# Shift, sums, centring and full tiles of the norms divided anew among the engines

### What is the reference?

```python
def layer_norm(x, g, b=None):
    xf = x.astype(jnp.float32)
    mu = jnp.mean(xf, axis=-1, keepdims=True)
    xc = xf - mu
    var = jnp.mean(xc * xc, axis=-1, keepdims=True)
    y = xc * lax.rsqrt(var + LN_EPS) * g.astype(jnp.float32)
    if b is not None:
        y = y + b.astype(jnp.float32)
    return y.astype(x.dtype)
...
    for layer in range(DEPTH):
        j = layer // 2
        if layer % 2 == 0:
            m = even_mixer(x, ev_w_in[j], ev_w_uk[j], ev_w_uv[j], ev_b_f[j], ev_w_o[j], rel_bias)
        else:
            m = odd_mixer(x, od_w_in[j], od_sgu_g[j], od_sgu_w[j], od_sgu_b[j], od_conv_w[j], od_w_o[j])
        x = layer_norm(ALPHA * x + m, ln_g[layer, 0], ln_b[layer, 0])
        f = conv_ffn(x, ffn_w_up[layer], ffn_conv_w[layer], ffn_w_down[layer])
        x = layer_norm(ALPHA * x + f, ln_g[layer, 1], ln_b[layer, 1])
...
        hx = modulate(rmsnorm(x, g_norm1[l]), mx[0], mx[1])
...
        x = x + mx[2] * (jnp.concatenate([att_x, hg_x], axis=-1) @ w_out[l])
        x = x + mx[5] * swiglu(modulate(rmsnorm(x, g_norm2[l]), mx[3], mx[4]), w_gu[l], w_down[l])
...
    return rmsnorm(x, g_final)
```

### Which lines change?

In `Residual`, the shift of a tile is taken off before its result is added to it (scaled by `-KD / ALPHA`, as the addition multiplies `x` by `ALPHA`), the squares follow their own tile's addition instead of the one after it, and the last tile enters the mean by a matmul of its own instead of through `zsum`. The table for Ln is loaded ahead of the last square, and the last split of the next stage's weights moves from `Residual` into `Norm`. In `Norm`, ACT copies the mean from PSUM to `mean_kept` in SBUF, DVE centres the first four tiles and POOL the other four, and the full tiles are made by POOL (even ones) and ACT (odd ones). The RMS norm behind the fourth layer norm squares `yt` with gain and shift applied on the fly, instead of reading the full tiles. The numbers of matmuls that only keep PE's clock up change as well.

```diff
+        mean_kept = ht[:, 0, :]
...
             def scalar(self, act):
                 self.first_high(act)
-                nt = RAW // self.per
                 def chunk(i, j, ahead):
+                    t = j // self.per
+                    if isinstance(i, int) and i * RAW + j == self.w.n - 1:
+                        load_table(ACT.Ln)
+                        self.square(act, i, t)
+                        return
                     self.high(act, i, j, ahead)
                     if j % self.per == self.per - 1:
-                        t = j // self.per
-                        if not (isinstance(i, int) and i * nt + t == 0):
-                            self.square(act, i, t - 1)
+                        if not isinstance(i, int) or i or t >= self.begun:
+                            self.square(act, i, t)
+                        elif t == self.begun - 1:
+                            for n in range(self.begun):
+                                self.square(act, 0, n)
                 self.after_tiles(act, chunk)
-                self.square(act, self.w.n // RAW, -1)
...
-                def take_off(i, r):
-
-                    t = i * nt + r
-                    x, b = xT[:, t, :], r % 2
+                def take_off(i, r, scale):
                     dve.wait_ge(nm["mean"], self.c["mean"] + 1)
-                    dve.wait_ge(acc_free[b], i * (nt // 2) + (self.f0[b] + r // 2 + 2))
-                    nc.vector.scalar_tensor_tensor(x, bank[6][:, :], -float(KD), x, ALU.mult, ALU.add).then_inc(nm["off"], 1)
-                    dve.wait_ge(nm["off"], i * nt + (self.c["off"] + r + 1))
+                    x = xT[:, i * nt + r, :]
+                    nc.vector.scalar_tensor_tensor(x, bank[6][:, :], scale, x, ALU.mult, ALU.add).then_inc(nm["off"], 1)
+                def add_tile(i, r):
+                    self.written(dve, (i, r))
                     dve.wait_ge(s_zsum, i * nt + (self.c["zsum"] + r + 1))
-                    nc.vector.tensor_tensor(zsum[:, :], zsum[:, :], x, ALU.add).then_inc(s_zsum, 1)
+                    nc.vector.tensor_tensor(zsum[:, :], zsum[:, :], xT[:, i * nt + r, :], ALU.add).then_inc(s_zsum, 1)
...
                 def chunk(i, j, ahead):
-                    b = self.bank_of(j)
+                    b, r = self.bank_of(j), j // self.per
+                    first = isinstance(i, int) and i * nt + r < self.begun
                     if self.mods:
                         self.mods.sum_both(dve, i, j)
-                    if j % self.per == self.per - 1:
-                        t0 = j // self.per
-                        x = xT[:, i * nt + t0, :]
-                        self.finished(dve, i, j)
+                    if j % self.per < self.per - 1:
+                        self.low(dve, i, j, ahead)
+                        return
+                    x = xT[:, i * nt + r, :]
+                    if not first:
+                        add_square(i, r - 1)
                         if self.gate is None:
-                            ins = nc.vector.scalar_tensor_tensor(x, x, ALPHA, bank[b][:, :], ALU.mult, ALU.add)
-                        else:
-                            ins = nc.vector.scalar_tensor_tensor(x, bank[b][:, :], modT[:, i * nt + (self.gate + t0), 0:1], x,
-                                                                 ALU.mult, ALU.add)
-                        self.emptied(ins, j)
-                        if isinstance(i, int) and i * RAW + j == self.w.n - 1:
-                            return
-                        self.low(dve, i, j, ahead)
-                        if self.gate is None and not (isinstance(i, int) and i * nt + t0 < 1):
-                            take_off(i, t0 - 1)
-                        if not (isinstance(i, int) and i * nt + t0 < 2):
-                            add_square(i, t0 - 2)
+                            take_off(i, r, -KD / ALPHA)
+                            dve.wait_ge(nm["off"], i * nt + (self.c["off"] + r + 1))
+                    self.finished(dve, i, j)
+                    if self.gate is None:
+                        ins = nc.vector.scalar_tensor_tensor(x, x, ALPHA, bank[b][:, :], ALU.mult, ALU.add)
                     else:
-                        self.low(dve, i, j, ahead)
+                        ins = nc.vector.scalar_tensor_tensor(x, bank[b][:, :], modT[:, i * nt + (self.gate + r), 0:1], x,
+                                                             ALU.mult, ALU.add)
+                    self.emptied(ins, j)
+                    if isinstance(i, int) and i * RAW + j == self.w.n - 1:
+                        return
+                    self.low(dve, i, j, ahead)
+                    if first and r == self.begun - 1:
+                        for n in range(self.begun):
+                            if self.gate is None:
+                                dve.wait_ge(acc_free[n % 2], self.f0[n % 2] + n // 2 + 2)
+                                take_off(0, n, -float(KD))
+                        for n in range(self.begun):
+                            if self.gate is None:
+                                add_tile(0, n)
+                            if n:
+                                add_square(0, n - 1)
+                    elif not first and self.gate is None:
+                        add_tile(i, r)
                 self.after_tiles(dve, chunk)
-                i = self.w.n // RAW
-                if self.gate is None:
-                    take_off(i, -2)
-                    take_off(i, -1)
-                for r in (-3, -2, -1):
-                    add_square(i, r)
+                add_square(self.w.n // RAW, -1)
...
+            def last_high(self, act):
+                self.high(act, 0, self.w.n - 1, False)
+            def last_low(self, dve):
                 self.low(dve, 0, self.w.n - 1, False)
...
+                    keep_clock(pe, 18)
                 if self.c["rstd"]:
                     pe.wait_ge(nm["rstd"], self.c["rstd"])
+                if self.kind == "ln":
+                    pe.wait_ge(s_zsum, self.zsum)
+                    pe.wait_ge(nm["off"], self.before.c["off"] + KD)
+                    nc.tensor.matmul(bank[6][:, :], mean_of[:, :], zsum[:, :], start=True, stop=False)
+                    self.before.last_written(pe)
+                    nc.tensor.matmul(bank[6][:, :], mean_of[:, :], self.x[:, KD - 1, :], start=False, stop=True).then_inc(nm["mean"], 1)
+                elif self.before:
+                    keep_clock(pe, 8)
                 if self.c["var"] and not self.source:
                     pe.wait_ge(nm["var"], self.c["var"])
                 if not self.source:
                     pe.wait_ge(nm["zsq"], self.zsq)
                     nc.tensor.matmul(bank[7][:, :], mean_of[:, :], zsq[:, :], start=True, stop=True).then_inc(nm["sum"], 1)
                     if self.right:
-                        keep_clock(pe, 20)
+                        keep_clock(pe, 16)
...
             def scalar(self, act):
-                load_table(ACT.Ln)
                 if self.source:
+                    load_table(ACT.Ln)
                     for t in range(KD):
-                        act.wait_ge(*self.source(t))
+                        act.wait_ge(nm["y"], self.source.at("y", t))
                         if t >= 2:
                             act.wait_ge(nm["sum"], self.at("sum", t - 2))
-                        nc.scalar.activation(sq[:, t % 2, 0:self.n], self.x[:, t, :], ACT.Square).then_inc(nm["sq"], 1)
+                        nc.scalar.activation(sq[:, t % 2, 0:self.n], yt[:, t % 3, 0:self.n], ACT.Square, bias=self.source.shift(t),
+                                             scale=self.source.gain(t)).then_inc(nm["sq"], 1)
+                        if t % 2:
+                            self.source.full(act, t)
                 e, r = A["place"]["eps"] + self.eps, rstd[:, 0:self.n]
                 if self.kind == "ln":
                     act.wait_ge(nm["mean"], self.at("mean", 0))
                     nc.scalar.activation(r, bank[6][:, :], ACT.Square).then_inc(nm["mean_sq"], 1)
+                    nc.scalar.activation(mean_kept, bank[6][:, :], ACT.Copy).then_inc(nm["mean_sq"], 1)
+                    self.before.last_high(act)
                     act.wait_ge(nm["var"], self.at("var", 0))
                     var = r
                 else:
+                    if self.before:
+                        self.before.last_high(act)
                     act.wait_ge(nm["sum"], self.summed())
                     var = bank[7][:, 0:self.n]
                 nc.scalar.activation(r, var, ACT.Ln, bias=cols[:, e:e + 1]).then_inc(nm["rstd"], 1)
@@ -1266,54 +1312,78 @@
                 if self.right:
                     for t in range(KD):
                         act.wait_ge(nm["y"], self.at("y", t))
+                        if t % 2:
+                            self.full(act, t)
```

(100 more changed lines are left out.)

### What did one profiled run look like?

One profiled execution on the slowest core, in us unless ns is written; L12 is line 12 of the kernel. 1 busy time (PEld: TensorE's weight loads), 2 busy tenths in 40 slices (PEclk: granted clock), 3 DMA queues, 4 the chain that ended last, 5 costly groups with the idle time before them and its releaser, 6 DMA issues. The chain is left out here.

```text
span 2261.0 us, 27321 instructions
## 1 busy us (share of the span) xinstructions
PE 2092.5 (93%) x9710; PEld 1658.7 (73%) x9710; DVE 1238.9 (55%) x1922; ACT 901.8 (40%) x1396; POOL 317.4 (14%) x404
## 2 busy tenths in 40 slices
PE   8999889999999899999999978779787998999997
PEld 6666547888888677778888847768665677888885
DVE  3666437788667646755654354555555534333333
ACT  4433543444422444344442244455447534232222
POOL 0033311100000211000000023544430002000000
PEclk9999899999999999999999989899898999999998
DMA  5211002566544322223333212100110022323321
GB/s 186 77 52 38 1 29 66 177 193 190 160 157 155 102 84 84 75 77 100 93 101 110 95 38 66 38 28 29 47 30 28 1 75 66 101 94 93 120 90 50
DMA packets 52628, 191.84 MB, mean 85 GB/s; under 512 B 5792, under 2 KB 8512, under 8 KB 52288
## 3 DMA queue, kind: packets, MB, share of 16 engines
q1 hardware_dynamic: 44672, 163.07, 22.8%
q0 software_dynamic: 7344, 27.27, 4.0%
q10 hardware_dynamic: 528, 0.40, 0.1%
HBM read 187.05 MB, written 3.67 MB: 84 GB/s over the span
## 5 line engine op out<-in xcount | busy, mean ns | idle before, releaser
L196 PE MATMUL psum<-xH,w_hi 128*128 128x512 f32 x1800 | 730.0, 406 | 38.4 <-DVE xL L1305 22.9
L196 PE MATMUL psum<-xL,w_hi 128*128 128x512 f32 x1800 | 712.0, 396 | 0.0
L196 PE MATMUL psum<-xH,w_lo 128*128 128x512 f32 x1800 | 711.6, 395 | 0.0
L166 DVE TENSOR_TENSOR w_lo<-w_raw,w_hi 128x1024 fp32r<-128x1024 f32 (+1 forms) x273 | 355.9, 1304 | 384.7 <-ACT w_hi L160 384.5
L160 ACT ACTIVATE w_hi<-w_raw 128x1024 fp32r<-128x1024 f32 (+1 forms) x273 | 303.4, 1111 | 396.1 <-PE psum L196 393.7
L196 PEld LDWEIGHTS psum<-xH,w_hi 128*128 128x128 f32 x1800 | 344.9, 192 | 138.9 <-DVE xL L1305 36.9
L196 PEld LDWEIGHTS psum<-xH,w_lo 128*128 128x128 f32 x1800 | 344.4, 191 | 74.5
L196 PEld LDWEIGHTS psum<-xL,w_hi 128*128 128x128 f32 x1800 | 345.0, 192 | 70.6 <-issue 3.1
L196 PE MATMUL psum<-hidH,w_hi 128*128 128x512 f32 x528 | 206.2, 391 | 0.0
L196 PE MATMUL psum<-hidH,w_lo 128*128 128x512 f32 x528 | 205.4, 389 | 0.0
L196 PE MATMUL psum<-hidL,w_hi 128*128 128x512 f32 x528 | 205.4, 389 | 0.0
(11 more groups left out here) (314 smaller groups left out, 2543.2 us busy)
## 6 DMA issues: line engine op xcount, KB each, us to landing
w_raw<-in_up SPq DMA_DIRECT2D x132, 512.0 KB, 3.5
w_raw<-in_down SPq DMA_DIRECT2D x48, 704.0 KB, 4.1
mod_raw<-in_mod POOLq DMA_DIRECT2D x48, 512.0 KB, 3.9
w_raw<-in_sb_in SPq DMA_DIRECT2D x26, 512.0 KB, 3.5
w_raw<-in_ev_in SPq DMA_DIRECT2D x23, 512.0 KB, 3.6
w_raw<-in_od_in SPq DMA_DIRECT2D x20, 512.0 KB, 3.5
w_raw<-in_ev_out SPq DMA_DIRECT2D x8, 512.0 KB, 3.6
w_raw<-in_od_out SPq DMA_DIRECT2D x8, 512.0 KB, 3.5
```

The costliest lines, as they stand in the source:

```text
L166: nc.vector.tensor_tensor(w_lo[:, s % SPLIT, 0:w.cols], raw[:, s, 0:w.cols], w_hi[:, s % SPLIT, 0:w.cols].bitcast(F32), ALU.subtract).then ...
L196: mm = nc.tensor.matmul(acc, a[:, slot % SPLIT, cut], b[:, k0 + k, :], start=start and n == 0, stop=stop and n == 2)
```

### What were the times without the change?

| | before |
|---|---|
| time, median of 3 runs | 2260.85 us (2259.45 to 2264.09) |
| profiled execution: its own time | 2262.61 us |
| profiled execution: span | 2261.0 us |
| PE busy, share of the span | 2092.5 us, 93% |
| DVE busy | 1238.9 us, 55% |
| ACT busy | 901.8 us, 40% |
| POOL busy | 317.4 us, 14% |
| mean granted PE clock | 0.964 of full speed |

### Faster or slower?

New time over old: 0.9954, so close to no change.

| | before | after |
|---|---|---|
| time, median of 6 runs | 2260.8 us (2259.45 to 2264.76) | 2251.75 us (2249.92 to 2253.41) |
| ratio to before | 1 | 0.9954, 95% interval 0.9944 to 0.9964 |
| profiled execution: its own time, span | 2262.61 us, 2261.0 us | 2249.92 us, 2248.3 us |

The kernel is faster by 0.46%, some 9 to 10 us, less than half of the forecast 23.5 us and 1.75 us above the forecast range. The profiled execution after is the fastest of its six, so the spans differ by more than the medians, 12.7 us.

A forecast was written before the change was run, and what follows sets the result against it. PE was taken to wait for the norms' chains where the change acts; gains of 10.5 us (three layer norms), 8, 3.5 and 1.5 us sum to 23.5 us, giving 2237 us, range 2225 to 2250 with 8 chances in 10.

The forecast's parts named there:

- PE waits for the norm's chain, not the other way: Between the last addition to xT and the next stage's first product, PE's useful work stops for 14.0 us.
- The root comes about 3.3 us sooner: On the norm's chain, fewer shift passes, tile sums and additions of squares bring the reciprocal root about 3.3 us sooner.
- POOL's four centrings take about 6 us and hold the first product's gain to 2.5 us, 3.5 us with the faster tiles, in each of three layer norms: Three layer norms: POOL centres four tiles before its first full tile; 3.5 us gained in each, 10.5 in all.
- POOL and DVE slowing each other in SBUF: Strongest way to a slower kernel: later first products, about 1 us lost at each of seven norms, 2268 us; slower: 0.03.
- The fourth layer norm with its RMS norm gives 8 us, 6 of them from squaring y at once: Root to next Ln, 13.2 us before: squaring from y saves about 6 us, faster tiles behind it some 2 more.
- 3.5 us in the RMS norm after the third mixer, 1.5 us in the final norm: Last two RMS norms: gains of 3.5 and 1.5 us, the final one from two additions of squares less.
- ACT making half of the full tiles speeds the tiles up: In norms, POOL no longer paces every tile at 1.24 us plus waiting; layer norm gain rises from 2.5 to 3.5 us.

### Why the gain was real, and less than half of the forecast

The kernel became faster because the norms' chains are shorter: the reciprocal root of each layer norm ends 3.4 to 3.8 us sooner after the last addition to `xT`, that of the last two RMS norms 1.0 and 1.8 us sooner. With the old centring and POOL making all full tiles again, so with the earlier shift, sums and squares, the squares from `y`, the moved table load and split and the new filler counts left of the change, the kernel took 0.9953 of the time before (0.9937 to 0.9968), and the whole change 0.9954 (0.9944 to 0.9964): the new division of centring and full tiles added nothing on balance. No run takes the parts that were left from one another. The cause of the missing gain is DVE's centring from the SBUF copy of the mean beside POOL's: 1,534 ns a pass, so that the first scaled tile started 3.1 us behind the root instead of 0.2 us, in four layer norms. With the one operand of DVE's four passes read from PSUM instead, the kernel took 2239.48 us, 0.9900 of before (0.9884 to 0.9915), and the passes 680 ns. With POOL centring nothing and DVE all eight tiles from the copy, the passes took 684 ns: it is the two engines together that made them slow. That kernel took 0.9944 of before (0.9929 to 0.9959), as POOL's first full tile was then held by DVE's passes from SBUF, 2.34 us; with all eight read from PSUM that tile took 0.77 us and the kernel 0.9931 (0.9917 to 0.9945).

Point by point:

- *PE waits for the norm's chain, not the other way.* Right: PE's first product came 14.0 us after the last addition began, and comes 12.6 us after it now (first layer norm).
- *The root comes about 3.3 us sooner.* Right: 10.2 to 10.6 us after the last addition became 6.8 to 6.9 us.
- *POOL's four centrings take about 6 us and hold the first product's gain to 2.5 us, 3.5 us with the faster tiles, in each of three layer norms.* This is the step that failed. POOL's four took 6.29 us, as supposed. But the sum gave DVE's own four centrings no price, as they had been hidden behind Ln and Exp, at 678 ns a pass from PSUM. From SBUF beside POOL they took 5.95 us and outlasted the root. PE's first product came 1.4 to 1.8 us sooner instead of 2.5 us. Reckoned from the last addition to the point where the next stage's weight splits run at their own pace, the three layer norms gave 2.2, 1.4 and 2.2 us, 5.7 instead of 10.5 us. With DVE reading PSUM the three gave 4.6, 3.7 and 4.8 us, and all norms 24.1 us by the same reckoning. That this is near the forecast 23.5 us is partly luck: the three gave more than their 10.5 us, and the fourth with its RMS norm 6.6 us instead of 8.
- The prediction named this very effect, POOL and DVE slowing each other in SBUF, but only as the way to a slower kernel, outside the sum, and at 1 us in each of seven norms, of which POOL centres in four. It cost 2.4 to 3.0 us in each layer norm (the difference to the run with PSUM), and the earlier root outweighed it.
- *The fourth layer norm with its RMS norm gives 8 us, 6 of them from squaring y at once.* 3.6 us. Some 3 us are the same wait. The other part was mis-sized: from the first scaled tile `y` to the next Ln it took 13.0 us before and takes 11.75 us now, 1.3 us less, since PE's own sums of the eight squares are busy for 9.76 of the last 10.04 us, at a granted clock of 0.84 of full speed. With DVE reading PSUM, and at a granted clock of 1.00, they still filled 8.41 of 8.96 us. So there was room for at most 4.6 us (13.0 less 8.41), not for 6.
- *3.5 us in the RMS norm after the third mixer, 1.5 us in the final norm.* 2.6 us, 0.9 us short, and 1.8 us, near.
- *ACT making half of the full tiles speeds the tiles up.* The prediction put 1 us on this in each of three layer norms. The way from the first split tile `xL` to where the next stage runs at its own pace changed by -1.0, +0.2 and -0.9 us. POOL makes half as many full tiles, but each takes 1.79 us instead of 1.24 us. Taken by itself, with all centring by DVE from PSUM, the half that ACT makes was worth 0.6, 0.8 and 1.4 us in the three, 6.2 us in all norms. The third mixer took 3.0 us more with it, a term that the prediction did not have.

The Trainium skill has the rule for this: "SBUF — State Buffer", section "SBUF: two separate sides", says that VectorE and GpSimd share a pair of ports that one instruction holds to its end, that a VectorE instruction needs it with two inputs in SBUF (against a GpSimd instruction that reads SBUF), and that the other side is blocked meanwhile rather than slowed. The traces agree: DVE's median pass took 1,747 ns beside POOL, where it took 684 ns in the mean with no centring by POOL; POOL's passes took 1,603 ns in the mean beside it, and 1,278 ns where DVE read one operand from PSUM; and with that operand in PSUM DVE's passes kept their time, 680 ns.

Outside the norms two differences are left. Ahead of the first norm the profiled execution after is 2.0 us in front, but this is not the change: the kernel with all eight centrings by DVE from the SBUF copy has the same code there as the one after, and reached the last addition of that stretch at 371.98 us, as before did at 371.86, and the one after at 369.91. In both late ones the granted clock from 310 to 335 us was 0.86 of full speed, in the one after 1.00.

In the third mixer, whose code is the same, the profiled execution after falls 2.6 us back. This loss goes with ACT's half of the full tiles: the mixer took 505.6 to 506.3 us in the profiled runs of all four kernels in which ACT makes every other full tile, and 502.9 us in both in which POOL makes them all. It is PE's clock. The same product follows the same wait of 2.1 us in all six. In the four the clock fell there (0.95 of full speed over the 32 us around it) and once more some 85 us later; in the two it stayed up at both places (1.00 over those 32 us). After:

```profile
1636.42 1.10 PE L2604 MATMUL psum<-sb_hT,rope_turn 128*128 128x512 f32 x2 [2.10 <-ACT sb_hT L2247]
...
1638.04 0.63 PE L196 MATMUL psum<-xH,w_lo 128*128 128x512 f32 x1
...
1641.00 0.40 PE L196 MATMUL psum<-xH,w_hi 128*128 128x512 f32 x1
```

With the old centring and all full tiles by POOL:

```profile
1636.10 1.10 PE L2595 MATMUL psum<-sb_hT,rope_turn 128*128 128x512 f32 x2 [2.11 <-ACT sb_hT L2238]
...
1637.49 0.39 PE L196 MATMUL psum<-xH,w_lo 128*128 128x512 f32 x1
```

In the first, matmuls of 0.63 us show the 1.2 GHz level until 1641.0; in the second they take 0.39 us, the 2.4 GHz level. How ACT's full tiles, some 300 us ahead of that product, come to lower the clock there stays open.

### What carries over to other kernels?

Work moved to POOL is not free for DVE: where both run passes over SBUF operands at the same time, price each DVE pass at up to its own time plus POOL's (here 0.68 and 1.28 us apart, 1.75 us together), and look whether one operand can stay in PSUM. A copy from PSUM to SBUF made so that POOL can help should serve POOL alone. Before a wait is written down as removed, ask which engine ends last behind it, and what the adding engine, here PE with its sums of squares, needs by itself. A gain in one stage can be paid for in a later one whose code is the same: ACT's half of the full tiles gained 6.2 us in the norms of the profiled runs and lost 3.0 us in the mixer behind them.

### What did the runs show of the hardware that was not expected?

- DVE subtracting 128x512 f32 tiles: 684 ns a pass from SBUF where POOL centres nothing, 680 ns from PSUM beside POOL, 1,534 ns (up to 1,754) from SBUF beside POOL. POOL's subtraction took 1,278 ns in the mean beside DVE reading PSUM and 1,603 ns beside DVE reading SBUF.
- POOL's full tile (one input in SBUF) took 0.77 us where DVE had PSUM work or none as it began, 1.66 us beside two of DVE's passes from SBUF, and 2.71 us where DVE's split of a weight chunk (1.22 us) came as well.
- A wait of the same 2.1 us ahead of the same product left PE at its upper clock level in two kernels and was followed by some 4 us at the lower level in four, and the two groups differ in who made half of the full tiles some 300 us earlier.
